# Four moves of waits and of order in a four-layer mLSTM, GLA and attention step

## The chip, the core and the metric

The kernel runs on one NeuronCore of one Trainium2 chip. The metric is device time in microseconds (us); three timed runs gave 1644.83, 1648.24 and 1649.88 us, a median of 1648.24. The engines are TensorE (PE; its weight loads are PEld), VectorE (DVE), ScalarE (ACT), GpSimd (POOL) and SyncE (SP). SP issues nearly all loads of weights; POOL issues the loads of small weights and the stores of states.

## The reference, cut to what matters

Four layers act on 128 context tokens and 256 latent tokens of width 1024, all in float32. Each layer modulates an RMS norm with shift and scale, mixes tokens, and adds the gated result; layers 0 and 3 are mLSTM, layer 1 is gated linear attention (GLA), layer 2 is neighbourhood attention.

```python
for l in range(DEPTH):
    mod_s = (silu(c) @ w_mod[l] + b_mod[l])            # and mod_p from c_ctx
    h = rmsnorm(y, norm_g[l]) * (1 + scale) + shift    # _modulate
    y = y + gate * mixer[l % 3](h)
# mLSTM: xm, z = split(h @ w_in); xc = silu(conv(xm)); q, k = xc @ block-diag; v = xm @ block-diag
#   ipre, fpre = [q k v] @ w_ig, [q k v] @ w_fg;  lf = log_sigmoid(fpre)
#   per head: scan with max-stabilised exponentials; states C, n, m are outputs
#   y = ((layernorm(h) + skip * xc) * silu(z)) @ w_out
# GLA:   o = scan(q, k, v, log-decays);  o = rmsnorm(o per head) * g;  y = (o * silu(r)) @ w_out
```

## The kernel before, in words

There is no scheduler: each engine has its own program, written out by hand in the order in which it runs, and engines wait for each other on counting semaphores. Activations lie transposed, 1024 features as 8 tiles of 128 partitions by 385 columns (128 context tokens, a zero, 256 latent tokens). PE multiplies 128 x 128 pieces of weights by such tiles; a product of float32 takes two passes, so 8 pieces are 16 matmuls.

Results come out through two PSUM banks, `acc[0]` and `acc[1]`. Every result has a number in one global list (`plan`, L96-102), and number n uses bank n % 2. PE may write number n when number n - 2 has been moved out (`bank`, L547), so the order in the list is the order on PE and also the order in which ACT or DVE must empty the banks. Six further banks, `mix`, hold a head's scores and sums.

Weights come through a ring of two SBUF slots, 2 MB a chunk, in two DMAs of 1 MB. SP asks for a chunk when the chunk two before it has been used up (L449). Each layer needs the 6 chunks of the next layer's modulation (`mod_part`: 16 matmuls `acc<-ring,sc`, then 4 transposes). In layer 0 they are spread over the heads: head h takes chunk 2h, then its own state `C0` (8 loads of 256 KB), then chunk 2h + 1.

Places that the change touches:

- mLSTM gates (ACT, L1227-1250). After the q, k, v products ACT forms log-sigmoid on rows: Abs, Exp (L1238), Ln (L1239), each with a load of its function table, then moves the context keys out of their bank, then a modulation part, then the four z2 tiles with Silu (`gates`, L1223). PE computes z2, then transposes gate rows (`cols`, L859) that need two further exponentials of ACT (L1245, L1246), then z3.
- A head of mLSTM (PE, L740-813). Scores `mix<-aq,ak`; the normaliser `acc<-aq,n0q`; the forward state `acc<-vtok,kw` in four tiles; modulation part 2h (L779); denominators; the backward state; n; modulation part 2h + 1; the products with C0 (`mix<-ring,qs`). ACT moves the eight state tiles into two buffers `cst`, and POOL stores each filled buffer to `new_C`; the second use of a buffer waits for its store (L1188).
- GLA's last norm (ACT L1339, DVE L1793-1804). Per head PE sums squares, ACT takes the root into `rstd`, DVE takes the reciprocal and multiplies. The root of head h waits until DVE has finished head h - 1 (L1341). The output product's first two tiles need both banks, so also the move of the last root.
- Layer 3's fold. Small weights (`z<-in_a_w_ig` to `z<-in_a_wv`) are loaded by POOL once layer 2 is over (L1896), transposed on PE (`fold_start`, L683), moved by ACT (L1112), multiplied on PE in 12 pieces and summed on DVE (`prepare`, L1509) into gate weights. On DVE and ACT the layer's norm stands ahead of it.

Of the kernel before, what the change touches and what calls it, by code (L numbers as in the profile page):

```python
# [33 lines left out]
KD = D // P  # L34
# [34 lines left out]
def plan():  # L69
# [13 lines left out]
    for l, kind in enumerate(KINDS):  # L83
# [6 lines left out]
        if kind == 0:  # L90
# [5 lines left out]
            for h in range(AH):  # L96
                first, second = mod(l + 1, 2 * h), mod(l + 1, 2 * h + 1)

                phases += [(f"first{h}", l, 0, 1), (f"ahead{h}", l, 0, 4)] + first
                phases += [(f"c0_{h}", l, 1, 0), (f"state{h}", l, 0, 5)] + second  # L100
                phases += [(f"rest{h}", l, 0, 9 if h < AH - 1 else 1)]
# [39 lines left out]
def trunk(nc, i, o):  # L141

    with ExitStack() as ctx:
# [126 lines left out]
        gq0 = dx[0][:, 0:2 * BH * NLAT].rearrange("p (d h t) -> p d h t", d=2, h=BH)  # L270
        gst = hT[:, 0:2 * BH * BDV]
        go3 = fqk[1][:, 0:KD * TC].rearrange("p (n t) -> p n t", n=KD)
        gsq = hT[:, 0:KD * TC].rearrange("p (n t) -> p n t", n=KD)
# [272 lines left out]
        def _(pe):  # L546
# [193 lines left out]
            def head(l, h):  # L740
# [18 lines left out]
                for k in range(HT):  # L759
                    mm(mix[:, P:P + NLAT], ak3[:, k, seg(TOK[1], P)], aq3[:, k, LAT:W], k == 0, k == HT - 1)  # L760
                group(mix[:, 512:512 + NLAT], [(ak3[:, k, seg(TOK[2], P)], aq3[:, k, LAT:W]) for k in range(HT)]
                      ).then_inc(s_ready, 1)

                ps = bank(headtile(l, h, N_QN))
                pe.wait_ge(n0_ready, ia + 1)
# [12 lines left out]
                state(0)  # L778
                if 2 * h <= MOD_CHUNKS:  # L779
                    mod_part(l + 1, 2 * h)  # L780

# [280 lines left out]
        def _(act):  # L1062
# [108 lines left out]
            def head(l, h):  # L1171
# [8 lines left out]
                for d in range(2):  # L1180
                    act.wait_ge(e_ready, 2 * H + d + 1)
                    nc.scalar.activation(pm[d][:, :], pm[d][:, :], ACT.Exp, scale=-1.0).then_inc(x_ready, 1)
                nc.scalar.preload_act_table(ACT.Sqrt)
                for q in range(4):
                    if q == 2 and 2 * h <= MOD_CHUNKS:
                        mod_part(l + 1, 2 * h)
                    if 2 * H + q // 2:
                        act.wait_ge(cst_out[q % 2], 16 * (2 * H + q // 2))  # L1188
                    for e in range(2):
                        move(headtile(l, h, N_ST + 2 * q + e), cst[q % 2][:, e * ADH:(e + 1) * ADH])  # L1190
# [17 lines left out]
            def mlstm(l):  # L1208
# [13 lines left out]

                def gates(name, k0):  # L1223
                    for e in range(4):
                        move(tile(name, l, e), z3[:, k0 + e, :], lambda ps: ps[:, 0:W], ACT.Silu)
# [11 lines left out]
                queries_keys(l, 0, 1)  # L1237
                link(nc.scalar.activation(r_t, r_t, ACT.Exp, scale=-1.0))  # L1238
                nc.scalar.activation(r_t, r_t, ACT.Ln, bias=1.0).then_inc(lse_ready, 1)  # L1239
                context_keys(l, 0)  # L1240
                if l == 0:
                    mod_part(0, 4)
                gates("z2", 8)
                act.wait_ge(rows_ready, ia + 1)
                nc.scalar.activation(r_fl[:, :], r_b[:, :], ACT.Exp, scale=-1.0)  # L1245
                nc.scalar.activation(r_ws[:, 0:P], r_ws[:, 0:P], ACT.Exp).then_inc(rows_exp, 1)  # L1246
                move(tile("cols", l), cols[:, :], lambda ps: ps[:, 0:256])
                gates("z3", 12)
# [90 lines left out]
            def rms(l, h):  # L1339
                if h:  # L1340
                    act.wait_ge(ub_ready, h)  # L1341
                move(rmstile(l, h), rstd[:, 0:TC], lambda ps: ps[:, 0:TC], ACT.Sqrt, bias=eps[:, 0:1])

# [56 lines left out]
            for l, kind in enumerate(KINDS):  # L1400
# [9 lines left out]
                else:  # L1410
                    norm(l)
                norm_scale(l)
                if kind == 0 and l:
                    fold_start(l)
                [mlstm, gla, natten][kind](l)
            done_before(act, DEPTH - 1)
# [5 lines left out]
        def _(dve):  # L1422
# [44 lines left out]
            def norm(l):  # L1467
                if l:
                    inverse(l)
# [39 lines left out]
            def prepare(l):  # L1509
# [26 lines left out]
                for n in range(12):  # L1536
                    if n == 3 and l == 0:
                        inverse(0)
                    x, m = divmod(n, 3)
# [163 lines left out]
            def gla(l):  # L1703
# [89 lines left out]
                for h in range(BH):  # L1793
                    moved(dve, rmstile(l, h))
                    link(nc.vector.reciprocal(rstd[:, 0:TC], rstd[:, 0:TC]))
                    for e in range(2):
                        n = 2 * h + e
                        ins = stt(go3[:, n, :], go3[:, n, :], vec[:, V_BOG + n:V_BOG + n + 1], rstd[:, 0:TC],
                                  ALU.mult, ALU.mult)
# [64 lines left out]
            for l, kind in enumerate(KINDS):  # L1864
                if l == 0:
                    prepare(0)
                mod_vectors(l)
                norm(l)
                if kind == 0 and l:
                    prepare(l)  # L1870
                [mlstm, gla, natten][kind](l)
                residual(l)
# [3 lines left out]
        def _(pool):  # L1876
# [16 lines left out]
            def mlstm(l):  # L1893
                ia = A_BEFORE[l]
                j = ia
                done_before(pool, l - 1)  # L1896
                for n, w in enumerate((i["a_w_ig"], i["a_w_fg"])):
# [3 lines left out]
                for n, w in enumerate((i["a_wq"], i["a_wk"], i["a_wv"])):  # L1901
                    pool.dma_start(wt_rows[:, seg(n * 512, 512)],
                                   w[j].rearrange("(f b) x o -> f (b x o)", b=32)).then_inc(fold_in, 16)

                for t, x in ((mask_f[:, 0:P], BIG), (mask_f[:, P:TC], 0.0), (mask_b[:, 0:2 * P], 0.0),
                             (mask_b[:, 2 * P:TC], BIG), (mask4[:, :], 1.0)):
                    ins = nc.gpsimd.memset(t, x)
# [121 lines left out]
```

## Time and profile before

| | |
|---|---|
| median of the three runs shown | 1648.24 us |
| the profiled execution's own time | 1656.73 us |
| its span, first to last instruction | 1655.0 us |
| PE busy | 1501.6 us (91%) |
| DVE busy | 614.5 us (37%) |
| ACT busy | 479.2 us (29%) |
| POOL busy | 158.3 us (10%) |
| DMA, mean over the span | 112 GB/s |

PE is busy most of the span, so a change is read from PE's idle stretches: a row of the time line tells in brackets how long the engine had been idle and what ended it. A matmul of the same form takes longer when the granted clock of TensorE is at its lower level; the view by stretches gives that clock as a share of 2.4 GHz.

### The profile page before, as it was taken

Reading aid. Unit: us, or ns where it says so; the run is one execution under the profiler, and the core shown is the slowest. Engines: PE = TensorE matmul, PEld = TensorE weight load, DVE = VectorE, ACT = ScalarE, POOL = GpSimd, SP = SyncE. Lnnn points to the kernel's source line nnn. Section 1 sums busy time; section 2 is a strip of 40 time slices with the busy share of each in tenths; the row PEclk is TensorE's granted clock in tenths of the full one; section 3 lists DMA queues with packets and bytes.
Section 4 is the critical chain, followed back from the end, with each engine's and each line's share of the span. In section 5 each row is a group of like instructions: output and inputs, shape, how many; then the busy total and the mean of one; then the engine's idle time right before and its main releaser. Section 6 shows DMA issues by size and latency. Waiting matters only on the chain. (4 is left out here: it accounts for less than half of the span.)

```text
span 1655.0 us, 15638 instructions
## 1 busy us (share of the span) xinstructions
PE 1501.6 (91%) x6053; PEld 845.6 (51%) x6053; DVE 614.5 (37%) x1052; ACT 479.2 (29%) x831; POOL 158.3 (10%) x158
## 2 busy tenths in 40 slices
PE   5899998998989899966889999899699999999898
PEld 3455454443455444545645545565455555445455
DVE  3432105454521303267431066371534015666400
ACT  2342313432300123353211122470244143443000
POOL 1000010110100100044014400000100010111000
PEclk9999999999999999988899999999899999999899
DMA  6422416643433221255038323281222223332230
GB/s 210 155 102 101 150 51 203 186 127 119 130 102 102 81 102 51 101 192 190 0 106 161 116 102 100 81 285 69 63 101 101 101 54 102 102 102 77 76 102 38
DMA packets 97892, 185.98 MB, mean 112 GB/s; under 512 B 6144, under 2 KB 22880, under 8 KB 97824
## 3 DMA queue, kind: packets, MB, share of 16 engines
q1 hardware_dynamic: 88616, 158.42, 30.1%
q0 software_dynamic: 8640, 26.46, 5.2%
q8 instruction: 48, 0.79, 0.2%
q10 hardware_dynamic: 568, 0.15, 0.1%
q14 instruction: 20, 0.16, 0.0%
HBM read 164.47 MB, written 20.54 MB: 112 GB/s over the span
## 5 line engine op out<-in xcount | busy, mean ns | idle before, releaser
L554 PE MATMUL acc<-hT,ring 128*128 128x385 f32 x1664 | 555.0, 495 | 19.3 <-DVE hT L1477 12.2
L554 PEld LDWEIGHTS acc<-hT,ring 128*128 128x128 f32 x1664 | 320.3, 193 | 251.1 <-issue 29.4
L554 PE MATMUL acc<-z,ring 128*128 128x385 f32 x512 | 170.9, 496 | 2.4 <-DVE xc L1687 1.8
L554 PEld LDWEIGHTS acc<-z,ring 128*128 128x128 f32 x512 | 98.7, 193 | 74.2 <-issue 8.0
L554 PE MATMUL mix<-ring,qs 128*128 128x512 f32 x256 | 112.7, 598 | 6.4 <-DVE qs L1651 6.4
L1495 DVE SCALAR_TENSOR_TENSOR y<-acc,modv,y 128x128 f32<-128x128 f32 x64 | 23.4, 413 | 223.8 <-PE acc L554 223.8
L554 PEld LDWEIGHTS mix<-ring,qs 128*128 128x128 f32 x256 | 48.3, 191 | 72.7 <-issue 72.7
L554 PE MATMUL acc<-ring,hT 128*128 128x512 f32 x192 | 84.8, 604 | 0.0
L554 PE MATMUL acc<-vtok,kw 128*128 128x512 f32 x128 | 61.6, 617 | 1.6 <-ACT cst L1078 1.5
L1143 ACT ACTIVATE hT<-y x24 | 12.6, 525 | 173.6 <-DVE y L1495 173.2
L554 PEld LDWEIGHTS acc<-ring,hT 128*128 128x128 f32 x192 | 37.1, 194 | 47.6 <-issue 47.6
L554 PE MATMUL acc<-ring,sc 128*32 128x512 f32 x384 | 49.3, 634 | 10.0 <-DMA ring<-in_w_mod 8.8
L1574 DVE TENSOR_SCALAR xc<-xm,vec x32 | 15.4, 481 | 107.3 <-ACT xm L1214 107.3
L1817 DVE RECIPROCAL cqr<-cqr 128x385 f32<-128x385 f32 x8 | 20.5, 2558 | 82.0 <-ACT cqr L1078 82.0
L554 PE MATMUL acc<-gr,ring 128*128 128x385 f32 x128 | 44.8, 512 | 6.6 <-ACT rstd L1078 6.4
L1078 ACT ACTIVATE cst<-acc 128x512 f32<-128x512 f32 x64 | 37.9, 597 | 43.8 <-PE acc L554 34.3
L1923 POOL TENSOR_SCALAR kw<-ktok,cols 128x512 f32<-128x512 f32 x16 | 24.9, 1562 | 217.4 <-ACT ktok L1078 187.0
L1206 ACT ACTIVATE hstd<-mvar,eps 128x3 f32<-128x3 f32 x8 | 2.4, 296 | 146.7 <-DVE mvar L1673 146.7
L554 PE MATMUL mix<-fqk 128*128 128x128 f32 x184 | 28.5, 326 | 17.2 <-issue 9.9
L1950 POOL TENSOR_TENSOR fqk<-fqk,gk 128x1536 f32<-128x1536 f32 x7 | 38.3, 5486 | 59.3 <-ACT fqk L1314 59.3
L554 PE MATMUL acc<-cg,ring 128*128 128x385 f32 x128 | 42.0, 487 | 1.1 <-DVE cg L1849 0.9
L1670 DVE BATCH_NORM_STATS2 stats<-mix 128x6 f32<-128x512 f32 x16 | 11.2, 699 | 81.2 <-PE mix L554 81.2
(310 smaller groups left out, 1856.9 us busy)
## 6 DMA issues: line engine op xcount, KB each, us to landing
ring<-in_w_mod SPq DMA_DIRECT2D x48, 1024.0 KB, 7.3
ring<-in_a_w_in SPq DMA_DIRECT2D x32, 1024.0 KB, 6.5
ring<-in_state_mlstm_C SPq DMA_DIRECT2D x64, 256.0 KB, 7.5
out_new_C<-cst POOLq DMA_DIRECT2D x32, 512.0 KB, 3.4
ring<-in_a_w_out SPq DMA_DIRECT2D x16, 1024.0 KB, 7.8
ring<-in_c_w_in SPq DMA_DIRECT2D x16, 1024.0 KB, 7.4
ring<-in_b_w_in SPq DMA_DIRECT2D x12, 1024.0 KB, 6.5
ring<-in_b_w_out SPq DMA_DIRECT2D x4, 1024.0 KB, 6.2
```

Source lines behind the costliest of these rows:

```text
L554: return nc.tensor.matmul(out, lhsT=lhsT, rhs=rhs, start=start, stop=stop)
L1078: nc.scalar.activation(out, src(ready(n)), func, **kw_).then_inc(acc_moved[n % 2], 1)
L1143: nc.scalar.activation(hT[:, bass.ds(it * (2 * W) + e * W, W)], y[:, bass.ds(it * (2 * W) + e * W, W)], ACT.Square).then_inc(sq_ready, 1)
L1206: nc.scalar.activation(hstd, mvar[:, 1::2], ACT.Sqrt, bias=eps[:, 0:1]).then_inc(std_ready, 1)
L1495: ins = stt(yc, acc[t % 2][:, seg(c, n)], mod_col(2, k, r), yc, ALU.mult, ALU.add)
L1574: nc.vector.tensor_scalar(out, x(1), w(V_CW + (3 * ia + 1) * AT_), w(V_CB + ia * AT_), ALU.mult, ALU.add).then_inc(conv_step, 1)
L1670: ins = nc.vector.bn_stats(stats3[:, t, :], src[t])
L1817: link(nc.vector.reciprocal(r3[:, k, :], r3[:, k, :]))
L1923: nc.gpsimd.tensor_scalar(kw[d][:, :], ktok[:, :], cols[:, seg(192 + 32 * d + h, 1)], None, ALU.mult).then_inc(kw_ready, 1)
L1950: nc.gpsimd.tensor_tensor(f, f, gk, ALU.mult).then_inc(lk_ready, 1)
```

## The change

No instruction of arithmetic is added or removed, only order, waits and one buffer; ACT gets one more table load in each mLSTM layer.

1. Gates: ACT moves the context keys (in layer 0 also the modulation rows) before Exp and Ln, and the two row exponentials stand after the third z2 tile, no longer after the fourth.
2. Heads: modulation part 2h stands before `acc<-aq,n0q` and the forward state on PE, and before the moves of the state tiles on ACT. The number list changes with it. It moves instructions in layer 0 alone, since layer 3 has no next layer.
3. Layer 3: ACT's moves and DVE's sums of the fold stand before the norm's scaling; the norm's reciprocal stands before the first fold sum. POOL asks for the fold's weights when layer 2's q and k are normalised (`qkn_ready`), not when layer 2 is over; its mask work still waits for that.
4. GLA: the roots use two buffers in turn, `rstd` and a part of `dx[1]`, so the root of head h waits for head h - 2.

Line numbers after the change are higher by 1 to 4. On PE, in head 1 of layer 0 (`acc<-ident,mst` are the transposes of the modulation rows), before:

```order
L554 MATMUL mix<-aq,ak 128x128 x4
L554 MATMUL mix<-aq,ak 128x256 x8
L554 MATMUL acc<-aq,n0q 32x256 x4
L554 MATMUL acc<-vtok,kw 128x512 x4
L641 MATMUL acc<-ident,mst 128x128 x4
L554 MATMUL acc<-ring,sc 32x512 x8
L554 MATMUL mix<-pm,ones 128x128
```

and now:

```order
L555 MATMUL mix<-aq,ak 128x128 x4
L555 MATMUL mix<-aq,ak 128x256 x8
L642 MATMUL acc<-ident,mst 128x128 x4
L555 MATMUL acc<-ring,sc 32x512 x8
L555 MATMUL acc<-aq,n0q 32x256 x4
L555 MATMUL acc<-vtok,kw 128x512 x4
L555 MATMUL mix<-pm,ones 128x128
```

The transposes and the modulation product have moved ahead of the normaliser and the forward state; the denominators (`mix<-pm,ones`) follow the state at once.

On ACT, in layer 0 behind the move of k (`fl` holds the gate rows, `mst` the modulation rows), before:

```order
L1238 ACT_TABLE_LOAD
L1238 ACTIVATE fl<-fl 64x384
L1239 ACT_TABLE_LOAD
L1239 ACTIVATE fl<-fl 64x384
L1078 ACTIVATE ktok<-acc 128x512
L1078 ACTIVATE mst<-acc 128x512
L1078 ACT_TABLE_LOAD
L1078 ACTIVATE z<-acc 128x385 x4
L1245 ACT_TABLE_LOAD
L1245 ACTIVATE r_mf<-r_ab 64x384
L1246 ACTIVATE rd<-rd 64x128
L1078 ACTIVATE cols<-acc 128x256
```

and now:

```order
L1079 ACTIVATE ktok<-acc 128x512
L1079 ACTIVATE mst<-acc 128x512
L1242 ACT_TABLE_LOAD
L1242 ACTIVATE fl<-fl 64x384
L1243 ACT_TABLE_LOAD
L1243 ACTIVATE fl<-fl 64x384
L1079 ACT_TABLE_LOAD
L1079 ACTIVATE z<-acc 128x385 x3
L1246 ACT_TABLE_LOAD
L1246 ACTIVATE r_mf<-r_ab 64x384
L1247 ACTIVATE rd<-rd 64x128
L1079 ACT_TABLE_LOAD
```

The keys' and modulation moves stand ahead of both exponentials' table loads, and the row exponentials stand behind the third z2 tile, with a load on either side; the fourth z2 tile comes behind the last load.

On DVE, at the start of layer 3 after the modulation vectors (`modv`), before:

```order
L1459 SCALAR_TENSOR_TENSOR modv<-modv,vec 128x16
L1465 RECIPROCAL mix<-rstd 128x385
L1474 TENSOR_TENSOR hT<-y,mix 128x385 x2
L1477 TENSOR_SCALAR hT<-hT,modv 128x128
L1474 TENSOR_TENSOR hT<-y,mix 128x385
L1477 TENSOR_SCALAR hT<-hT,modv 128x128
```

and now:

```order
L1461 SCALAR_TENSOR_TENSOR modv<-modv,vec 128x16
L1515 MEMSET xm 128x16 x2
L1515 MEMSET kw 128x128
L1515 MEMSET r_ab 64x768
L1515 MEMSET r_mf 64x384
L1519 COPY z<-ident 128x128 x4
L1525 COPY kw<-ident 16x4x4 x4
L1467 RECIPROCAL mix<-rstd 128x385
L1546 TENSOR_TENSOR kw<-acc,wt 128x16x16
L1546 TENSOR_TENSOR rd<-acc,wt 128x256
L1550 TENSOR_TENSOR kw<-kw,rd 128x16x16
```

The norm's products `hT<-y,mix` have gone behind the fold's sums, and the reciprocal now stands between the fold's preparation and its first product.

The diff:

```diff
@@ -96,7 +96,7 @@
             for h in range(AH):
                 first, second = mod(l + 1, 2 * h), mod(l + 1, 2 * h + 1)
 
-                phases += [(f"first{h}", l, 0, 1), (f"ahead{h}", l, 0, 4)] + first
+                phases += first + [(f"first{h}", l, 0, 1), (f"ahead{h}", l, 0, 4)]
                 phases += [(f"c0_{h}", l, 1, 0), (f"state{h}", l, 0, 5)] + second
                 phases += [(f"rest{h}", l, 0, 9 if h < AH - 1 else 1)]
             phases += [("turned", l, 0, 4), ("out", l, 4, 8)]
@@ -269,6 +269,7 @@
         gs03, kft3 = v3(gs0, 2 * BH, BDV), v3(kft, 2 * BH, P)
         gq0 = dx[0][:, 0:2 * BH * NLAT].rearrange("p (d h t) -> p d h t", d=2, h=BH)
         gst = hT[:, 0:2 * BH * BDV]
+        grms = [rstd[:, 0:TC], dx[1][:, 0:TC]]
         go3 = fqk[1][:, 0:KD * TC].rearrange("p (n t) -> p n t", n=KD)
         gsq = hT[:, 0:KD * TC].rearrange("p (n t) -> p n t", n=KD)
 
@@ -761,6 +762,8 @@
                 group(mix[:, 512:512 + NLAT], [(ak3[:, k, seg(TOK[2], P)], aq3[:, k, LAT:W]) for k in range(HT)]
                       ).then_inc(s_ready, 1)
 
+                if 2 * h <= MOD_CHUNKS:
+                    mod_part(l + 1, 2 * h)
                 ps = bank(headtile(l, h, N_QN))
                 pe.wait_ge(n0_ready, ia + 1)
                 for k in range(HT):
@@ -776,8 +779,6 @@
                            vtok[:, 0:ADH], True, True).then_inc(acc_ready, 1)
 
                 state(0)
-                if 2 * h <= MOD_CHUNKS:
-                    mod_part(l + 1, 2 * h)
 
                 for d in range(2):
                     pe.wait_ge(p_ready, 2 * H + d + 1)
@@ -1181,9 +1182,9 @@
                     act.wait_ge(e_ready, 2 * H + d + 1)
                     nc.scalar.activation(pm[d][:, :], pm[d][:, :], ACT.Exp, scale=-1.0).then_inc(x_ready, 1)
                 nc.scalar.preload_act_table(ACT.Sqrt)
+                if 2 * h <= MOD_CHUNKS:
+                    mod_part(l + 1, 2 * h)
                 for q in range(4):
-                    if q == 2 and 2 * h <= MOD_CHUNKS:
-                        mod_part(l + 1, 2 * h)
                     if 2 * H + q // 2:
                         act.wait_ge(cst_out[q % 2], 16 * (2 * H + q // 2))
                     for e in range(2):
@@ -1220,8 +1221,8 @@
                 pair_loop(tile("z", l), 8, lambda it, e, ps: nc.scalar.activation(
                     z[:, bass.ds(it * (2 * W) + e * W, W)], ps[:, 0:W], ACT.Silu))
 
-                def gates(name, k0):
-                    for e in range(4):
+                def gates(name, k0, first=0, end=4):
+                    for e in range(first, end):
                         move(tile(name, l, e), z3[:, k0 + e, :], lambda ps: ps[:, 0:W], ACT.Silu)
 
                 act.wait_ge(late_in, 16 * LATE)
@@ -1235,15 +1236,16 @@
                 link(nc.scalar.activation(r_t, r_x, ACT.Abs))
                 values(l, 0)
                 queries_keys(l, 0, 1)
-                link(nc.scalar.activation(r_t, r_t, ACT.Exp, scale=-1.0))
-                nc.scalar.activation(r_t, r_t, ACT.Ln, bias=1.0).then_inc(lse_ready, 1)
                 context_keys(l, 0)
                 if l == 0:
                     mod_part(0, 4)
-                gates("z2", 8)
+                link(nc.scalar.activation(r_t, r_t, ACT.Exp, scale=-1.0))
+                nc.scalar.activation(r_t, r_t, ACT.Ln, bias=1.0).then_inc(lse_ready, 1)
+                gates("z2", 8, 0, 3)
                 act.wait_ge(rows_ready, ia + 1)
                 nc.scalar.activation(r_fl[:, :], r_b[:, :], ACT.Exp, scale=-1.0)
                 nc.scalar.activation(r_ws[:, 0:P], r_ws[:, 0:P], ACT.Exp).then_inc(rows_exp, 1)
+                gates("z2", 8, 3, 4)
                 move(tile("cols", l), cols[:, :], lambda ps: ps[:, 0:256])
                 gates("z3", 12)
                 if l == 0:
@@ -1337,9 +1339,9 @@
                 rms(l, BH - 1)
 
             def rms(l, h):
-                if h:
-                    act.wait_ge(ub_ready, h)
-                move(rmstile(l, h), rstd[:, 0:TC], lambda ps: ps[:, 0:TC], ACT.Sqrt, bias=eps[:, 0:1])
+                if h > 1:
+                    act.wait_ge(ub_ready, h - 1)
+                move(rmstile(l, h), grms[h % 2], lambda ps: ps[:, 0:TC], ACT.Sqrt, bias=eps[:, 0:1])
 
             def natten(l):
 
@@ -1409,9 +1411,9 @@
                     mod_columns(0, 3)
                 else:
                     norm(l)
-                norm_scale(l)
                 if kind == 0 and l:
                     fold_start(l)
+                norm_scale(l)
                 [mlstm, gla, natten][kind](l)
             done_before(act, DEPTH - 1)
             for n in range(2 * NT):
@@ -1465,7 +1467,7 @@
                 link(nc.vector.reciprocal(mix[:, 0:W], rstd[:, :]))
 
             def norm(l):
-                if l:
+                if KINDS[l]:
                     inverse(l)
                 inv = mix[:, 0:W]
                 dve.wait_ge(mod_ready, l + 1)
@@ -1534,8 +1536,8 @@
 
                 w5 = wt4.rearrange("p (m o f) -> p m f o", m=3, o=4)
                 for n in range(12):
-                    if n == 3 and l == 0:
-                        inverse(0)
+                    if n == (3 if l == 0 else 0):
+                        inverse(l)
                     x, m = divmod(n, 3)
                     t = tile(f"fold{x}", l, m)
                     g_ = g4[:, :, m // 2, :]
@@ -1792,10 +1794,10 @@
                 ins.then_inc(q0_ready, 1)
                 for h in range(BH):
                     moved(dve, rmstile(l, h))
-                    link(nc.vector.reciprocal(rstd[:, 0:TC], rstd[:, 0:TC]))
+                    link(nc.vector.reciprocal(grms[h % 2], grms[h % 2]))
                     for e in range(2):
                         n = 2 * h + e
-                        ins = stt(go3[:, n, :], go3[:, n, :], vec[:, V_BOG + n:V_BOG + n + 1], rstd[:, 0:TC],
+                        ins = stt(go3[:, n, :], go3[:, n, :], vec[:, V_BOG + n:V_BOG + n + 1], grms[h % 2],
                                   ALU.mult, ALU.mult)
                     link(ins)
                     for c, w, g in ((0, P, 0), (P, NLAT, LAT)):
@@ -1865,9 +1867,9 @@
                 if l == 0:
                     prepare(0)
                 mod_vectors(l)
-                norm(l)
                 if kind == 0 and l:
                     prepare(l)
+                norm(l)
                 [mlstm, gla, natten][kind](l)
                 residual(l)
 
@@ -1893,7 +1895,8 @@
             def mlstm(l):
                 ia = A_BEFORE[l]
                 j = ia
-                done_before(pool, l - 1)
+                if l:
+                    pool.wait_ge(qkn_ready, 2 * KD)
                 for n, w in enumerate((i["a_w_ig"], i["a_w_fg"])):
                     for d in range(2):
                         pool.dma_start(wg_rows[:, seg((2 * n + d) * 512, 512)],
@@ -1902,6 +1905,7 @@
                     pool.dma_start(wt_rows[:, seg(n * 512, 512)],
                                    w[j].rearrange("(f b) x o -> f (b x o)", b=32)).then_inc(fold_in, 16)
 
+                done_before(pool, l - 1)
                 for t, x in ((mask_f[:, 0:P], BIG), (mask_f[:, P:TC], 0.0), (mask_b[:, 0:2 * P], 0.0),
                              (mask_b[:, 2 * P:TC], BIG), (mask4[:, :], 1.0)):
                     ins = nc.gpsimd.memset(t, x)
```

## Rows read from the trace of the kernel before

**Rows 1.** Page, part 1: busy time and share of the span by engine.
```profile
PE 1501.6 (91%) x6053; PEld 845.6 (51%) x6053; DVE 614.5 (37%) x1052; ACT 479.2 (29%) x831; POOL 158.3 (10%) x158
```

**Rows 2.** Waits of PE: who waited for whom, total us, times, longest.
```profile
PE acc L554 <- DMA ring<-in_w_mod: 8.8, 3, 4.8
...
PE acc L619 <- issue: 5.6, 2, 2.8
```

**Rows 3.** Time line, gates of layer 0: start, us, instruction, [idle before, releaser].
```profile
202.53 22.67 PE L554 MATMUL acc<-hT,ring 128*128 128x385 f32 x64 [3.06 <-ACT ktok L1078]
...
227.58 0.31 ACT L1246 ACTIVATE rd<-rd 64x128 f32<-64x128 f32 x1
227.99 0.55 PE L619 MATMUL acc<-ident,r_ab 64*128 64x64 f32 x3 [2.78 <-issue]
...
228.57 23.82 PE L554 MATMUL acc<-hT,ring 128*128 128x385 f32 x64
```

**Rows 4.** Stretches: span, busy per engine, granted clock, DMA share, GB/s.
```profile
228.00:231.00 3.00, 3.00 (x8) 1.96 (x9) 0.00 (x0) 1.67 (x2) 1.83 (x2) 0.50 1.06 408
...
275.80:279.10 3.30, 0.03 (x2) 0.04 (x2) 3.27 (x3) 2.22 (x6) 0.94 (x2) 0.93 1.05 417
```

**Rows 5.** Time line of PE, gates of layer 3: z2, then z3.
```profile
1330.32 20.91 PE L554 MATMUL acc<-hT,ring 128*128 128x385 f32 x64
...
1354.60 22.32 PE L554 MATMUL acc<-hT,ring 128*128 128x385 f32 x64
```

**Rows 6.** Time line of PE, layer 0: normaliser, modulation products of heads 0 and 2.
```profile
261.61 0.64 PE L554 MATMUL acc<-aq,n0q 128*32 128x256 f32 x8
...
265.99 1.92 PE L554 MATMUL acc<-ring,sc 128*32 128x512 f32 x16
...
279.10 3.37 PE L554 MATMUL acc<-ring,sc 128*32 128x512 f32 x16 [3.27 <-DMA ring<-in_w_mod]
...
385.94 3.64 PE L554 MATMUL acc<-ring,sc 128*32 128x512 f32 x16 [4.84 <-DMA ring<-in_w_mod]
```

**Rows 7.** One tile, ring, on SP: C0 loads of head 0 (254.9 to 258.3 us).
```profile
DMA to landing us min/median/max: 7.1/9.8/12.3
```

**Rows 8.** One tile, out_new_C: stores of layer 0's four heads (250 to 440 us).
```profile
DMA to landing us min/median/max: 3.1/4.1/6.6
```

**Rows 9.** Time line, start of layer 3: norm, fold, first product.
```profile
1163.28 1.08 POOL L1899 DMA_DIRECT2D z<-in_a_w_ig  x2 [108.93 <-DVE y L1495]
...
1165.80 2.57 DVE L1465 RECIPROCAL mix<-rstd 128x385 f32<-128x385 f32 x1 [1.63 <-ACT rstd L1078]
...
1169.34 0.34 DVE L1477 TENSOR_SCALAR hT<-hT,modv 128x128 f32<-128x128 f32 x1
...
1173.66 3.96 PE L619 MATMUL acc<-ident,z 48*128 48x48 f32 x28 [8.51 <-DMA z<-in_a_wv]
...
1178.26 0.28 ACT L1078 ACTIVATE wt<-acc 128x96 f32<-128x96 f32 x1
...
1180.12 0.43 DVE L1544 TENSOR_TENSOR kw<-acc,wt 128x256 f32<-128x256 f32 x1 [3.18 <-PE acc L554]
...
1190.82 10.60 PE L554 MATMUL acc<-hT,ring 128*128 128x385 f32 x32 [1.29 <-issue]
1190.98 0.42 DVE L1556 COPY n0q<-vec 128x512 f32<-128x512 f32 x1
```

**Rows 10.** Time line of PE, layer 0: the first product behind the norm.
```profile
56.27 12.29 PE L554 MATMUL acc<-hT,ring 128*128 128x385 f32 x32 [2.62 <-DVE hT L1477]
```

**Rows 11.** Time line, GLA's last norm and the output product.
```profile
799.12 2.55 DVE L1795 RECIPROCAL rstd<-rstd 128x384 f32<-128x384 f32 x1 [14.48 <-ACT rstd L1078]
...
810.01 2.55 DVE L1795 RECIPROCAL rstd<-rstd 128x384 f32<-128x384 f32 x1 [0.65 <-ACT rstd L1078]
...
815.68 13.42 PE L554 MATMUL acc<-gr,ring 128*128 128x385 f32 x32 [6.38 <-ACT rstd L1078]
```

**Rows 12.** Stretches of 20 us, same columns: one inside a long product.
```profile
500.00:520.00 20.00, 20.00 (x64) 11.64 (x63) 2.42 (x6) 1.05 (x2) 0.00 (x0) 1.00 0.33 106
```

## The prediction on record

> **What bounds the kernel now.** I read the busy time first [rows 1]: the reader is to see PE at 91% and every other engine at 37% or less. The profiled execution took 1656.73 us, 8.5 more than the median of 1648.24; its span is 1655.0, so PE was idle for 153 us in it. The kernel can only get shorter where one of those idle stretches goes, or where PE runs at a better clock. Next I read the list of PE's waits [rows 2] for the names that the change touches, then the time line around each, where the bracket gives PE's idle time and what ended it, and last the view by stretches for the clock. The bracket is not the whole price: behind it the granted clock was 0.50 in one such stretch, its lower level of 1.2 GHz [rows 4], and the same 64 matmuls that took 20.91 with no wait ahead took 22.67 and 23.82 behind waits [rows 3, 5]. So each removed wait is counted with the slow product behind it.
>
> **Part 1, gates.** In layer 0, z2 starts after 3.06 of idle that ended with ACT's move of the context keys; the code puts two exponential table loads ahead of it. It then takes 22.67 where 20.91 is the undisturbed price, 1.76 over. Then `cols` waits 2.78, until ACT has done its row exponentials (the second ended at 227.89, the transposes began at 227.99), and z3 takes 23.82, 2.91 over [rows 3, 5]. Sum 3.06 + 1.76 + 2.78 + 2.91 = 10.5. Layer 3 has no first wait (z2 20.91), but the second one: 5.6 in two such waits, less 2.78, leaves 2.8, and z3 takes 22.32, 1.41 over: 4.2 [rows 2, 5]. Together 14.7. What hides the moved work: Exp, Ln and the loads now lie beside the first z2 tiles. A tile is 20.91 / 4 = 5.2 of PE, two banks give ACT about 10 before PE needs the first tile's, and the work was what PE idled 3.06 for. The row exponentials with one load cost PE 2.78 behind the fourth tile; behind the third, with one more load, they have a tile's 5.2. Queued behind them on ACT are the fourth z2 tile and `cols`, which PE doesn't need before that. If the second cover fails, at most the two waits of 2.8 stay and this part gives 9; I take 14.7.
>
> **Part 2, heads of layer 0.** PE waits for modulation chunk 2h + 1 3.27 in head 0 and 4.84 in head 2 [rows 6]; the third of the three waits is 8.8 - 3.27 - 4.84 = 0.7 [rows 2]. The products behind the long ones take 3.37 and 3.64, where the undisturbed one takes 1.92 [rows 6], so at most 3.27 + 1.45 + 0.69 + 4.84 + 1.72 = 12.0 can go. SP asks for that chunk when chunk 2h is used up. Chunk 2h's product moves ahead of the normaliser and the forward state, from 265.99 to 261.61 in head 0 [rows 6], so the request is 4.4 earlier and also passes ahead of the state's stores on POOL. In head 2 4.4 is nearly the whole wait, 4.84: I take 5.7 of 6.6. In head 0 the DMA engines are already full: C0's loads, issued up to 258.3, take up to 12.3, so to about 270.5 [rows 7], and 417 GB/s flow just before the product [rows 4], at which 2 MB need 5.0. An earlier request gains only what the engines have free: between 0 and 4.7, I take 2.3. Head 1 I take at 0.
>
> The price is the forward state, now behind product and transposes, some 2.5 later (1.92 and four transposes). Behind it ACT's moves of the state, POOL's stores of `new_C` from two buffers, and ACT's second use of a buffer all shift; a store lands after 3.1 to 6.6, median 4.1 [rows 8]. If that became PE's wait, up to 2.5 in each of heads 0 to 2 comes back, and the part gives 0.5 instead of 8.0; the nearest row for the lower end is the store of 6.6, for the upper the one of 3.1. At the median the second use comes after the denominators and scores, so I take 8.0, from 0.5 to 12.
>
> The DMA engines ran at a share of 1.05 before head 0's product [rows 4], so stores and weight loads contend. The Trainium skill, "DMA: Bandwidth & Descriptors", section "Queues, rings and completion order", says that each DMA engine takes turns between the queue rows that have work, a packet at a time; by it POOL's stores and SP's earlier chunk would each be stretched, instead of one standing behind the other. That gives the store rival below; the store rows, 3.1 to 6.6 for one size, fit it but don't show it.
>
> **Part 3, fold of layer 3.** PE stood 8.51 until the last small weight, which POOL had begun to ask for at 1163.28 after waiting 108.93 for the end of layer 2 [rows 9]. The new condition, q and k of layer 2 normalised, comes inside those 108.93, at a time when POOL has nothing else to do, and on its queue only mask work stands behind the loads, which keeps its old wait. So the weights lie there, and PE's transposes start about 1165.5, when the norm's roots have emptied the banks (the reciprocal of before started at 1165.80). ACT's last move ended 1178.54, 4.88 behind the transposes' start: now 1170.4. The reciprocal stands next on DVE, 2.57: 1173.0. The sums took from 1180.12 to 1191.40 with the copy of n, 11.3: 1184.3. The first column of h then takes what it took behind the reciprocal, 1169.68 - 1168.37 = 1.3: the first product starts 1185.6, where it started 1190.82 [rows 9]. That is 5.2, but it had been fed at once, and now waits about 3 for h. Layer 0 already has this order, and there the same product takes 12.29 behind 2.62 of idle, where here it took 10.60 [rows 9, 10]: 1.7 back. DVE's later columns, 0.7 each, lose another 0.5. I take 3.0, from 0 to 5.2.
>
> **Part 4, GLA roots.** PE waits 6.38 for the last root's move, which waits until DVE has done the third of four heads, and the first 32 matmuls then take 13.42, to 829.10, against 10.60 for such a product [rows 9, 11]. Two heads of DVE take 810.01 - 799.12 = 10.89, 5.45 each, with 0.65 of waiting for a root that the second buffer takes away: 4.80 each. DVE ends the fourth at 799.12 + 4 x 4.80 = 818.3. The last root now moves when the second is done, 799.12 + 9.6 = 808.7, and PE is free from 815.68 - 6.38 = 809.3; I let the product start at 810.0. It takes both tiles head by head, so three quarters, 8.0, run beside DVE, and the last quarter, 2.6, after 818.3: 820.9. That is 8.2 earlier; I take 8.0, and 4 if that last quarter and what follows it run at the lower clock.
>
> **Sum.** 14.7 + 8.0 + 3.0 + 8.0 = 33.7. From the profiled 1656.73 it leaves 1623.0, and 8.5 below that, where the median stands, 1614.5. No part moves more bytes than before; I carry the saving over whole.
>
> **Rivals.** *Late stores.* The heads' stores delay PE as above: part 2 gives 2 instead of 8, time 1620.5. For it: 6.6 for one store, full DMA engines [rows 4, 8]. Against: the chunk's request moves by more (4.4) than the state (2.5). *Norm behind the fold.* If the weights still came late, PE's transposes would start at 1173.66, the moves end 1178.54, and reciprocal, sums and first h bring the product to 1178.54 + 2.57 + 11.28 + 1.31 = 1193.7, 2.9 late, with 1.7 for the clock: -4.6 instead of +3.0, time 1622. Against: POOL had been idle 108.93 before it asked [rows 9]. *Slower: the clock.* The clock falls behind idle stretches; if the rearranged short waits left PE at its lower level over longer products, each us of such work that ran at 1.00 would take two. It decides from 34 us of work on: there the 33.7 are eaten. With 45 us so, the time is 1659. For it: 0.50 in a stretch in which PE was full [rows 4]. Against: inside a long product the clock is 1.00 [rows 12], and the change only shortens idle, except in part 3. *It moves the waits only.* PE waits as long for the next thing in each place: 1648. For it: two banks couple all engines in one order. Against: in each place I found the next wait worked out above, and it is shorter.
>
> **How the numbers follow.** Forecast 0.72, with its own range of 1608 to 1621: at the low end every part at its upper bound, 14.7 + 12 + 5.2 + 8.2 = 40.1; at the high end 12 + 6 + 2 + 7 = 27. Late stores 0.13, norm behind the fold 0.05, clock 0.05, waits moved 0.05. The range reaches from 1608, less 2 for the scatter of the three runs, to 1626, over both middle rivals and a partial failure of part 1 (14.7 to 9): 1606 to 1626. A change of 0.3%, 5 us, is about what a measurement here can tell: faster by more 0.90 (the first three cases), within 0.05, slower 0.05.
>
> **What would show it.** In the profile after: z2 of layer 0 with no wait ahead and near 20.9, `cols` with none and z3 near 20.9 in both layers (part 1); the product of chunk 2h + 1 in head 2 with under 1 of idle and in head 0 with 0 to 3, and no new wait of PE ended by ACT's state moves (part 2); fold transposes of layer 3 with no wait for a DMA, and the first product about 5 after them less than before, behind about 3 of idle (part 3); the out product of GLA with under 1.5 of idle before it, and the roots no longer waiting for the head just before (part 4). I am wrong if z2's tiles wait for ACT, if state stores hold PE, or if the mean clock falls below the level of before.

## The result, and the profile after

The changed kernel takes 1627.9 us (four runs, 1626.7 to 1628.3) where the kernel before takes 1649.1 (four runs): ratio 0.9871, 95% interval 0.9854 to 0.9887, so 21.3 us less. The forecast was 1614.5, 33.7 less, with a range from 1606 to 1626. The sign was right; the gain came to 63% of the forecast, and the time lies 1.9 above the range. The profiled execution took 1628.19, 28.5 less than the one of before, which was itself above its median.

The first part of the page, with the columns as in [rows 1]:

```profile
PE 1491.3 (92%) x6053; PEld 842.2 (52%) x6053; DVE 614.1 (38%) x1052; ACT 478.5 (29%) x831; POOL 158.0 (10%) x158
```

PE's own busy time fell by 10.3: the same 6053 instructions, fewer of them at the lower clock (the mean granted clock is 0.968, and was 0.961). The rest of the profiled difference is idle time.

The time line of PE at the gates, first layer 0, then layer 3 (start, us, instruction, and in brackets the idle time before it and its releaser):

```profile
198.63 21.01 PE L555 MATMUL acc<-hT,ring 128*128 128x385 f32 x64
219.58 0.40 PE L620 MATMUL acc<-ident,r_ab 64*128 64x64 f32 x3
...
220.32 20.98 PE L555 MATMUL acc<-hT,ring 128*128 128x385 f32 x64 [0.28 <-ACT z L1079]
...
1308.69 20.91 PE L555 MATMUL acc<-hT,ring 128*128 128x385 f32 x64
...
1330.27 20.98 PE L555 MATMUL acc<-hT,ring 128*128 128x385 f32 x64 [0.28 <-ACT z L1079]
```

The waits of 3.06 and 2.78 are gone, and z2 and z3 take 20.9 to 21.0 in both layers [rows 3, 5].

The same view at GLA's output product, and at the fold of layer 3 with its first product:

```profile
798.53 10.72 PE L555 MATMUL acc<-gr,ring 128*128 128x385 f32 x32 [0.93 <-ACT dx L1079]
...
1146.66 3.85 PE L620 MATMUL acc<-ident,z 48*128 48x48 f32 x28 [0.43 <-ACT rstd L1079]
...
1166.93 12.85 PE L555 MATMUL acc<-hT,ring 128*128 128x385 f32 x32 [3.32 <-DVE hT L1479]
```

GLA's product waits 0.93 instead of 6.38 and runs at a granted clock of 1.00 [rows 11]. The fold no longer waits for a DMA; its product waits 3.32 for h and is slow, both as worked out [rows 9, 10].

What PE waits for in the heads of layer 0, from the list of PE's waits (total us, times, longest), is the new entry:

```profile
PE acc L555 <- ACT cst L1079: 9.5, 4, 3.8
```

The entry for `in_w_mod`, 8.8 in three waits [rows 2], is gone from the list. (The kernel before had 1.5 in three waits for `cst`, of which 0.3 in layer 0.) On the time line of the changed kernel these are the four waits, all in front of the second half of the backward state:

```profile
264.68 3.78 PE L555 MATMUL acc<-vtok,kw 128*128 128x512 f32 x4 [3.77 <-ACT cst L1079]
...
318.76 1.98 PE L555 MATMUL acc<-vtok,kw 128*128 128x512 f32 x4 [1.44 <-ACT cst L1079]
...
371.36 2.42 PE L555 MATMUL acc<-vtok,kw 128*128 128x512 f32 x4 [2.74 <-ACT cst L1079]
...
422.17 1.98 PE L555 MATMUL acc<-vtok,kw 128*128 128x512 f32 x4 [1.58 <-ACT cst L1079]
```

Three of the parts went as forecast and the second did not. The cause stands one step further back, on ACT and POOL in head 0, in the changed kernel:

```profile
256.44 0.82 POOL L1933 DMA_DIRECT2D out_new_C<-cst  x1 [32.77 <-ACT cst L1079]
...
264.03 1.09 ACT L1079 ACTIVATE cst<-acc 128x512 f32<-128x512 f32 x2 [6.38 <-DMA out_new_C<-cst]
```

POOL stores the first pair of state tiles at 256.44; ACT may fill that buffer again only at 264.03, when the store has landed, and stood idle for 6.38 until then. PE's backward state came to need it at 260.9.

### The profile page after: what moved, and what is told of

It is laid out like the page before. It is cut to its first block and busy times, and to the rows that moved or that the text cites. A ratio compares the mean times of both kernels' runs of the same rounds, so it can differ in the third digit from the quotient of the medians.

```text
span 1626.5 us, 15636 instructions
## 1 busy us (share of the span) xinstructions
PE 1491.3 (92%) x6053; PEld 842.2 (52%) x6053; DVE 614.1 (38%) x1052; ACT 478.5 (29%) x831; POOL 158.0 (10%) x158
## 5 line engine op out<-in xcount | busy, mean ns | idle before, releaser
L555 PEld LDWEIGHTS acc<-vtok,kw 128*128 128x128 f32 x128 | 21.9, 193 | 43.4 <-ACT cst L1079 28.7
L555 PE MATMUL mix<-fqk 128*128 128x128 f32 x184 | 28.5, 326 | 17.2 <-issue 10.0
L1927 POOL TENSOR_SCALAR kw<-ktok,cols 128x512 f32<-128x512 f32 x16 | 24.9, 1560 | 192.1 <-ACT ktok L1079 175.0
```

Source lines behind the costliest of these rows:

```text
L555: return nc.tensor.matmul(out, lhsT=lhsT, rhs=rhs, start=start, stop=stop)
L1927: nc.gpsimd.tensor_scalar(kw[d][:, :], ktok[:, :], cols[:, seg(192 + 32 * d + h, 1)], None, ALU.mult).then_inc(kw_ready, 1)
```

## The experiments

Each time is a median, each ratio against the kernel before on the same chip. The parts: `heads` is the second, `gates` the first, `roots` the fourth, `fold` the third.

| kernel | median us | ratio to before, 95% interval | us less |
|---|---|---|---|
| changed, second measurement | 1628.3 | 0.9865, 0.9846 to 0.9883 | 22.3 |
| gates alone | 1636.5 | 0.9919, 0.9901 to 0.9937 | 13.4 |
| roots alone | 1641.7 | 0.9950, 0.9931 to 0.9969 | 8.3 |
| fold alone | 1647.8 | 0.9980, 0.9967 to 0.9993 | 3.3 |
| heads alone | 1651.9 | 1.0003, 0.9986 to 1.0019 | -0.5 |
| all but heads | 1625.6 | 0.9853, 0.9829 to 0.9877 | 24.3 |
| all but heads, again | 1627.4 | 0.9853, 0.9829 to 0.9876 | 24.2 |
| changed, three buffers | 1621.6 | 0.9823, 0.9806 to 0.9841 | 29.2 |
| changed, three buffers, again | 1622.6 | 0.9834, 0.9813 to 0.9855 | 27.4 |
| heads alone, three buffers | 1646.5 | 0.9980, 0.9966 to 0.9995 | 3.3 |
| all but heads, three buffers | 1625.1 | 0.9848, 0.9825 to 0.9871 | 25.1 |

**Before, a second profile.** No edit; one execution of 1654.03.

> The kernel before, unchanged, profiled a second time. Theory A (the first profile was typical): PE waits for chunks of in_w_mod 8.8 us in three waits again, and the last product of layer 3 (z, first 64 matmuls) takes 23.6 again; own time about 1649 to 1657. Theory B (the first profile was one of the longer executions, and what made it longer are waits that differ from run to run): the waits for in_w_mod sum to under 4 us, or the time lost to the lower clock is several us less, and the own time is near 1649.

Its waits for chunks, from the list of PE's waits:

```profile
PE acc L554 <- DMA ring<-in_w_mod: 7.4, 3, 4.2
```

Neither theory holds whole: 7.4 is not under 4, as theory B had it, but less than the 8.8 of theory A, whose own time it fits. In the six other profiles with the old order of the heads the same waits sum to between 4.1 and 9.5, so the 8.8 on which the forecast rested is inside the spread, near its upper end. The last product took 23.60 again.

**All but the heads.** The head's lines as in the kernel before, on PE, on ACT and in the number list:

```diff
-                phases += first + [(f"first{h}", l, 0, 1), (f"ahead{h}", l, 0, 4)]
+                phases += [(f"first{h}", l, 0, 1), (f"ahead{h}", l, 0, 4)] + first
...
                 state(0)
+                if 2 * h <= MOD_CHUNKS:
+                    mod_part(l + 1, 2 * h)
...
                 for q in range(4):
+                    if q == 2 and 2 * h <= MOD_CHUNKS:
+                        mod_part(l + 1, 2 * h)
```

> The change without its second part: modulation part 2h back behind the forward state. Theory A (in the profiles, head by head, the part gained 1.0 us in all, the chunk waits going and waits for the state buffers coming): 1629 us, 1 slower than the changed kernel. Theory B (typical runs of before wait less for the chunks than its profile did, so the part only adds the waits for the stores): 1620 to 1622, 6 to 8 faster than the changed kernel.

> The change without its second part again: ratio 0.983 to 0.988 as before, about 25 us faster than the kernel before, 3 to 5 slower than the three buffers with the new order, and a wider scatter than these, since its chunk waits differ from run to run.

1625.6 and 1627.4, 24 less than before: the change is not worse for the lack of its second part. The ratio, 0.985, lies between those of theory A (0.988) and theory B (0.982 to 0.984), and the interval (0.9829 to 0.9877) reaches about to both, so it settles neither. The list of PE's waits of the first of them shows the trade the other way round:

```profile
PE acc L555 <- DMA ring<-in_w_mod: 4.6, 3, 2.7
...
PE acc L555 <- ACT cst L1079: 0.5, 2, 0.3
```

The scatter, 1621.7 to 1633.6 in the first measurement and 1622.0 to 1628.3 in the second, is wider than the 1620.6 to 1623.0 of three buffers with the new order, as expected the second time.

**Heads alone.** The same lines, put into the kernel before.

> The kernel before with the second part alone. Theory A: 1648, 1 faster than before, with four waits of PE ended by ACT's cst moves of 9.5 us in all and none for in_w_mod. Theory B: 1655 to 1657, 6 to 8 slower than before, with the same waits in its profile.

1651.9, ratio 1.0003: worth nothing, against 8.0 in the forecast. Theory B's loss of 6 to 8 lies outside the interval (at most 3.1 slower), theory A's gain of 1 inside it. Its profile has no wait for `in_w_mod` and this in its place:

```profile
PE acc L554 <- ACT cst L1078: 7.9, 5, 3.4
```

**Three state buffers in the changed kernel.** The third is a part of hT that no head uses. ACT waits for the store three fills earlier, not two, and before it squares y into hT for the next layer it waits for the third buffer's stores.

```diff
+        cst = cst + [hT[:, NT * ADH:NT * ADH + 2 * ADH]]
...
-                    if 2 * H + q // 2:
-                        act.wait_ge(cst_out[q % 2], 16 * (2 * H + q // 2))
+                    s, u = (4 * H + q) % 3, (4 * H + q) // 3
+                    if u:
+                        act.wait_ge(cst_out[s], 16 * u)
...
-                                       cst[q % 2].rearrange("p (k n) -> p k n", k=2)).then_inc(cst_out[q % 2], 16)
+                                       cst[s].rearrange("p (k n) -> p k n", k=2)).then_inc(cst_out[s], 16)
```

> The changed kernel with a third buffer for states (a part of hT that is free in the heads), so that ACT's moves of the backward state need not wait for the store of the forward state. If late stores are what holds PE: the cst waits of 9.5 us fall under 2, the slow state product of head 0 (3.78 instead of 1.88) goes, and the time is 1616 to 1618, 10 to 12 faster than the changed kernel. Rival: the chunk 2h + 1 is then waited for again, since PE reaches it earlier: cst waits gone, 3 to 6 us of in_w_mod waits back, 1621 to 1625. Second rival: the waits named cst are for something else (ACT itself late): they stay near 9 and the time stays 1628.

> The changed kernel with three state buffers again, now on one chip with the versions that keep the old order of the heads. As measured before, ratio 0.981 to 0.984 to the kernel before (1620 to 1623). If the moved modulation part is worth anything once its price is paid, it is faster than both versions below that have the old order; if not, they are level.

1621.6 and 1622.6, some 6 less than the changed kernel. The time is that of the first rival, not the 1616 to 1618 of the first theory; the waits for the buffers fell under 2, as the theory had it, and of the 3 to 6 of chunk waits that the rival wanted 1.56 came back. What is left is in head 0 only (time line of PE):

```profile
263.44 1.02 PE L556 MATMUL acc<-ktok,cols 128*2 128x512 f32 x2 [1.65 <-ACT cst L1080]
...
266.61 1.92 PE L556 MATMUL acc<-ring,sc 128*32 128x512 f32 x16 [1.56 <-DMA ring<-in_w_mod]
```

Of 9.5 of waits for the buffers 1.65 stay, and 1.56 of a chunk wait appears behind it. This version is the fastest measured. On one chip its median is 4.8 and 2.5 below those of the two versions that keep the old order of the heads; the intervals of the ratios overlap, but heads alone with three buffers, below, point the same way. So with its price paid the moved part is worth some 3.

**The parts one by one.** The changed kernel again, then gates, roots and fold each put alone into the kernel before. The core of each, in that order:

```diff
-                link(nc.scalar.activation(r_t, r_t, ACT.Exp, scale=-1.0))
...
                 context_keys(l, 0)
...
+                link(nc.scalar.activation(r_t, r_t, ACT.Exp, scale=-1.0))
...
+                gates("z2", 8, 0, 3)
...
-                move(rmstile(l, h), rstd[:, 0:TC], lambda ps: ps[:, 0:TC], ACT.Sqrt, bias=eps[:, 0:1])
+                move(rmstile(l, h), grms[h % 2], lambda ps: ps[:, 0:TC], ACT.Sqrt, bias=eps[:, 0:1])
...
-                norm(l)
                 if kind == 0 and l:
                     prepare(l)
+                norm(l)
```

> The changed kernel unchanged, beside the single parts and the same runs of before. If the parts add up and the heads are worth 0 (as the second part alone measured, 1.0003), it is 23 to 26 us faster than before (ratio 0.984 to 0.986); by the forecast, 33.7 (0.980).

> The first part alone (both mLSTM layers). By the forecast's working 14.7 us faster (ratio 0.991). Rival (the gain comes only with the clock of the other parts, or is lost again in the heads, where PE now arrives earlier than the loads): under 10.

> The fourth part alone, the two buffers for GLA's roots. By the forecast's working 8.0 us faster (ratio 0.995); rival, the last quarter and what follows at the lower clock: 4.

> The third part alone, the fold of layer 3 ahead of its norm with the early loads. By the forecast's working 3.0 us faster (ratio 0.998), from 0 to 5.2; the profile should show the product behind about 3.3 of idle and 12.9 long, as in the changed kernel.

13.4, 8.3 and 3.3 against 14.7, 8.0 and 3.0 in the forecast: each term of the sum lies within its interval, and the rivals of gates (under 10) and roots (4) lie outside theirs. In the profile of fold alone the product has the forecast's shape:

```profile
1162.75 3.85 PE L619 MATMUL acc<-ident,z 48*128 48x48 f32 x28 [0.43 <-ACT rstd L1078]
...
1183.00 12.29 PE L554 MATMUL acc<-hT,ring 128*128 128x385 f32 x32 [3.32 <-DVE hT L1477]
```

With the heads at -0.5 the four add up to 24.5; the change measured 21.3 and 22.3, just under the 23 to 26 expected with the heads at 0, with intervals of about 3 to either side. The second profile of the changed kernel has the same four waits for the buffers, but they sum to less than the 9.5 of the first:

```profile
PE acc L555 <- ACT cst L1079: 6.5, 4, 3.6
```

**Heads alone with three buffers, and the third buffer without the heads.** The two edits above, combined.

> The kernel before with the second part alone and three state buffers. If the stores were the price of the part: 4 to 7 us faster than before (ratio 0.996 to 0.9975), since the old order of the heads lost 4 to 9 us to chunk waits in six profiles, and 3 us of waits stay as in the changed kernel with three buffers. By the forecast's sum, 8.0 (0.995). If something else cancels the part, 0 (1.000), as without the third buffer.

> The change without its second part, with three state buffers. In the old order PE waits only 0.5 us for the state moves, so the third buffer should bring nothing: level with the version without the second part within 2 us. If it is as fast as the three buffers with the new order, the third buffer speeds something other than the new order's waits, and the reading of the stores is wrong.

With the buffer the second part gains 3.3 (interval 0.8 to 5.6) where it gained nothing; that is under the 4 to 7 expected, and its profile still has 2.95 of buffer wait and 2.09 of chunk wait in head 0. In the old order the buffer brings nothing that can be told (0.9848 against 0.9853, intervals of about 0.0023 to either side), which fits the reading that it works through the wait that the new order made; 1 or 2 us would not show.

## Why the prediction was off

**Gates, fold, roots: right.** 25.7 forecast, 25.0 measured one by one. The named covers held: ACT's exponentials lie beside z2's tiles, the fold's weights lay ready (POOL asked for them at 1035 instead of 1163), and of GLA's first 32 matmuls, which end at 809.25, about the last quarter ran behind DVE's last multiplication (805.30 to 806.33). There is some luck in the 13.4 of gates: between the profiles of before and of gates alone the waits and products that I named give 13.9, and a further 2.6 comes from a product of layer 3 that I had not counted (last section). The interval, 10.4 to 16.3, can't tell the one sum from the other.

**Heads: the step that failed.** The prediction put the price as a range from 0 to 2.5 in each of three heads and then took 0, "At the median the second use comes after the denominators and scores, so I take 8.0". Two things in that step were wrong. Of the work it names only the denominators, 2.2, stand between the forward and the backward state; the scores stand ahead of both. In the changed kernel PE needs the buffer again 4.5 to 4.6 behind the issue of the head's first store (in head 0 at 260.9). And it took the median of all landings, 4.1, read in a kernel that asks for the chunk behind the stores; what counts is the first store of each head, and with the chunk asked for ahead of it that one lands later. Layer 0, from the views of `out_new_C` around each issue and from PE's time line, in the first profile of each kernel:

| head | 0 | 1 | 2 | 3 |
|---|---|---|---|---|
| landing of its first store, before | 6.1 | 3.2 | 4.7 | 3.3 |
| the same, changed | 7.6 | 5.3 | 6.6 | 5.5 |
| PE's wait for the buffer, before | 0.30 | none | none | none |
| the same, changed | 3.77 | 1.44 | 2.74 | 1.58 |

How much room there was before the change stands in its trace, on ACT and PE in head 0, then on ACT in head 1:

```profile
271.65 1.09 ACT L1078 ACTIVATE cst<-acc 128x512 f32<-128x512 f32 x2 [3.07 <-DMA out_new_C<-cst]
...
272.30 1.98 PE L554 MATMUL acc<-vtok,kw 128*128 128x512 f32 x4 [0.30 <-ACT cst L1078]
...
326.38 0.60 ACT L1078 ACTIVATE cst<-acc 128x512 f32<-128x512 f32 x1 [2.66 <-PE acc L554]
```

In head 0 ACT was already idle for 3.07 until the store had landed, and PE waited 0.30 for it: no slack at all. In heads 1 and 2 ACT waited for PE (2.66) and not for the store, in both profiles of before, so there was slack, but less than the change took. The modulation part of 2.5 stood between the forward state and the denominators and was the time in which the store landed. In head 0, moving it ahead brought the backward state from 4.6 behind the first store's issue (265.49 to 270.12) to 2.6 (256.44 to 259.03), while the buffer came free 6.2 behind that issue before and 7.6 now. What leaves the chunk's wait so comes back as a wait for the store: 8.8 of the one before, 9.5 of the other after (7.4 and 6.5 in the second profiles). A smaller new price, 1.1 in three waits, is the forward state's wait for ACT's move of the modulation rows (`mst`); the third buffer doesn't remove it.

Part of the price is again the lower clock: in head 0 of the changed kernel the four matmuls behind the wait took 3.78, and 1.98 before. This is the rival of late stores, given 0.13, and the prediction's own sign of being wrong, state stores that hold PE; its 2 for the part lies within the interval of heads alone (-3.1 to 2.3). Head 3's wait of 1.58 costs nothing: in the kernel before PE stood as long a little later, for DVE, and no longer does:

```profile
437.14 13.97 PE L554 MATMUL mix<-ring,qs 128*128 128x512 f32 x32 [1.57 <-DVE qs L1651]
```

Heads alone at 1.0003 and the third buffer at some 6 less show the trade; that PE's waits named cst are a store's landing and not ACT's lateness is shown by the buffer alone removing most of them.

**The shared DMA engines.** The stretch of head 0's wait in the changed kernel, with the columns of [rows 4]:

```profile
261.00:264.70 3.70, 0.02 (x1) 0.02 (x1) 3.63 (x3) 0.67 (x2) 0.00 (x0) 0.84 1.05 415
264.70:268.50 3.80, 3.80 (x5) 1.24 (x6) 3.73 (x4) 1.01 (x3) 0.71 (x1) 0.50 0.84 326
```

The DMA engines were full (share 1.05, 415 GB/s) while PE did nothing, and the four matmuls behind ran at a granted clock of 0.50. In head 0, then, asking for the chunk 4.4 earlier made the store late instead of the chunk. The stores of layer 0 in the changed kernel landed so (one tile, `out_new_C`, 240 to 440 us):

```profile
DMA to landing us min/median/max: 3.1/4.4/7.7
```

Against 3.1/4.1/6.6 before [rows 8], the slowest is 1.1 slower.

The prediction counted it as a gain that the chunk's request passes ahead of the stores; so the chunk's load is under way when they are issued. In head 1 the DMA share behind the first store's issue was 0.45 before (319.8 to 323.0) and 1.05 now (312.7 to 318.0). Over all profiles the first store lands after 5.9 to 6.4 in head 0 and 3.2 in head 1 with the old order (eight profiles), after 7.2 to 8.6 and 5.1 to 5.3 with the new one (six); in heads 2 and 3 the two spreads overlap. With the landings of the old order, the 4.5 to 4.6 above and the 0.65 by which PE resumes behind ACT (264.03 to 264.68), I estimate waits of 3 to 5 in all in place of the measured 6.5 to 9.5, so the earlier need and the later landing each made about half; no run takes them apart, and that the chunk's load is what stretches the store is argued from these figures. The Trainium skill, "DMA: Bandwidth & Descriptors", section "Queues, rings and completion order", has each DMA engine take turns between queue rows at packet granularity; the longer landing fits that rule, but no run here tells it from another way of sharing.

**The base.** I carried the saving of one profiled execution over to the median whole. Its 8.8 of chunk waits were on the high side: over the eight profiles with the old order they run from 4.1 to 9.5, and only one is higher. So the second part had less to win in a usual run than the 12.0 I listed as its upper bound. The second profile of before (7.4) and those without the moved heads (4.6 and 8.3) show that the size varies; they don't settle how much of the 12 us that the forecast missed is due to it. The failed step accounts for about 8 of them: 8.0 forecast, -0.5 measured. The rest, 24.5 for the sum of parts against 21 to 22 for the whole, is within the intervals.

**The slower rival and the others.** The mean granted clock rose from 0.961 to 0.968, against the clock rival. Norm behind the fold and waits merely moved failed in the places of parts 1, 3 and 4; in part 2 the last is what happened.

## What to carry to other kernels

Work that stands between two uses of a buffer gives the buffer's store time to land. Before moving it, read in the trace when that very store lands and when the buffer is needed again. Where the engine that refills it waits for the DMA and the next engine already waits for the refill, there is no slack; elsewhere the slack is what lies between, and it can be smaller than what is moved. Then ask what the move does to the store itself: a load that is asked for earlier may run beside it. A wait on a DMA in one profile is a sample: take its size from several executions before counting it as a gain, and give a moved transfer a free buffer along with its new place.

## What the runs showed that I had not expected

The output product of layer 3, 200 us behind the gates and touched by no part, stands behind the same short waits in every kernel, but not at the same clock. Before and after, PE's time line:

```profile
1560.13 23.60 PE L554 MATMUL acc<-z,ring 128*128 128x385 f32 x64 [0.91 <-DVE xc L1687]
```

```profile
1534.22 20.96 PE L555 MATMUL acc<-z,ring 128*128 128x385 f32 x64 [0.92 <-DVE xc L1689]
```

It took 22.9 to 23.8 in all six profiles without the gates part and 20.96 in all eight with it, 2.6 less. In both kernels the clock was at its lower level ahead of it, from the end of a wait of 4.03 for DVE on; in the kernel before it stayed there into the product (0.50 from 1560 to 1564, 1.00 from 1568 on), in the changed one it was back at 1.00 when the product began. Stretches of it were granted 0.82 before and 1.00 after:

```profile
1560.00:1575.00 15.00, 14.87 (x38) 8.57 (x39) 1.75 (x1) 0.00 (x0) 0.00 (x0) 0.82 0.00 1
```

```profile
1534.00:1549.00 15.00, 14.78 (x46) 8.77 (x47) 1.76 (x1) 0.00 (x0) 0.00 (x0) 1.00 0.01 1
```

So a change upstream can decide the clock behind a wait that it doesn't touch; by what path stays open, and so does why the kernel before spreads over 13 us from run to run (1643.9 to 1656.8 in 55 runs) and the changed one over 3 (nine runs). Neither of the first two parts does that alone: gates alone spread over 7.6, heads alone over 9.7.
